# A decoder layer's opening reordered, and mixer weights stored as bf16 from the ring instead of converted from DRAM to DRAM

### What does this kernel compute?

```python
def reference(x, mem, positions, ...):          # x (8, 2048, 1024) f32
    h = x
    h = h + 0.5 * _swiglu(_rmsnorm(h, ffn1_norm), wg1, wu1, wd1)   # D_FF = 2816
    h = h + _mixer(h, mem, positions, ...)
    h = h + 0.5 * _swiglu(_rmsnorm(h, ffn2_norm), wg2, wu2, wd2)
    return _rmsnorm(h, final_norm)

def _rmsnorm(x, g):
    return x * rsqrt(mean(x * x, axis=-1) + EPS) * g

def _mixer(h, mem, ...):
    u = _rmsnorm(h, mix_norm)
    z = u @ w_in                       # one projection: latent attention, gated linear attention, cross-attention, gates
    ...                                # causal MLA (8 heads), chunked GLA (4 heads), attention into 256 memory tokens
    merged = gates[0] * o_mla + gates[1] * o_gla + gates[2] * o_x
    return merged @ w_out
```

### What does the change do?

The opening takes tiles 0, 1 and 2 through `xa`/`xo`/`xr` and raises the `gw` blocks from three to four; tile 2 has no VectorE summing any more. Tile 3's normalisation moves behind the memory projections, and its input is requested after `mo`. The DRAM-to-DRAM conversion is gone: when a mixer block of tile 0 has landed in its ring slot as bf16, SyncE's queue stores the slot to `wb`, and the next load into that slot waits for the store. The planner's seed 0 changes, and it sets its turn to 47 before the mixer.

```diff
 def ffn1_steps(pace):
-    x1 = []
+    ns = PARTS[0][1]
     for c in range(8):
         pace.all([("xa", 0, c), ("xo", 0, c)])
-        x1 += [("xa", 1, c), ("xo", 1, c)]
-    pace.all([("xr", 0), ("gw", 0, 0), ("gw", 1, 0)] + [("xn", 0, c) for c in range(8)] + [("gw", 2, 0)])
-    pace.all(x1 + [("xr", 1), ("gw", 0, 1), ("gw", 1, 1)] + [("xn", 1, c) for c in range(8)] + [("gw", 2, 1)])
-    down = [x for t in JOINT[1] for x in down_steps(1, 0, t)]
-    pace.weave([[("gu", 1, 3, 0), ("gu", 1, 3, 1)] + [("gu", 1, j, 2) for j in range(4)]], [norm_steps("x", 2)], [down])
+    pace.all([("xr", 0)] + [("gw", j, 0) for j in range(3)])
+    for c in range(8):
+        pace.all([("xa", 1, c), ("xo", 1, c)])
+    pace.all([("xr", 1), ("gw", 3, 0)])
+    x2 = [[("xa", 2, c), ("xo", 2, c)] for c in range(8)]
+    n, d = [[("xn", t, c) for c in range(8)] for t in range(2)], [down_steps(1, 0, t) for t in range(2)]
+    for x in [[("gw", 0, 1), ("gw", 1, 1)], *x2[0:4], [("gw", 2, 1)], *x2[4:8], [("xr", 2), ("gw", 3, 1)], n[0][0:4],
+              [("nm", "x", 2, c) for c in range(8)], d[0][0:4], [("gu", 1, 0, 2)]]:
+        pace.all(x)
+    pace.weave([[("gu", 1, j, 2) for j in range(1, ns)]], [n[0][4:8] + d[0][4:8] + n[1] + d[1]])
+    pace.all(down_steps(1, 0, 2))
     joint(pace, 1, side_steps())
...
-    o = [[("const",)], [], x3[0:2], x3[2:4], [], [], x3[4:6], x3[6:8], x3[8:9], *rope[0], x3[9:11], x3[11:13], *rope[1], x3[13:15], x3[15:17]]
-    o += [[("mq", i)] for i in range(4)] + [[("mo",)], [], [("mn",)], []]
-    o += [[("mk", h)] for h in range(4)] + [[("mv", a, b)] for a in range(2) for b in range(2)]
-    return o + rope[2] + rope[3]
+    o = [[("const",)], [], *rope[0], *rope[1]]
+    o += [[("mq", i), ("mq", i + 1)] for i in (0, 2)] + [[("mo",)], [], [("mn",)], []]
+    o += [[("mk", h), ("mk", h + 1)] for h in (0, 2)] + [[("mv", a, b) for b in range(2)] for a in range(2)]
+    o += [x for c in range(8) for x in ([x3[c]], [])[:1 + c % 2]]
+    return o + [[x3[8]], x3[9:11], x3[11:13], x3[13:15], x3[15:17]] + rope[2] + rope[3]
...
         if n >= NRING:
             engine, count = RELEASE[LOADS[n - NRING]]
             lane.wait_ge(done[engine], count)
+            if LOADS[n - NRING] in KEPT:
+                lane.wait_ge(slot_kept[n % NRING], 16 * KEPT[LOADS[n - NRING]])
...
                 if not from_f32(block):
-                    sp.wait_ge(converted, 16 * NMB)
                     b, n = MB[block[0], block[2]]
+                    kept = (block[0], 0, block[2])
+                    sp.wait_ge(slot_kept[PLACE[kept] % NRING], 16 * KEPT[kept])
                     ring_load(sp, e, block, ring[PLACE[block] % NRING][:, 0:n], wb_d[b][:, 0:n])
-            if s == ("gw", 2, 1):
-                sp.wait_ge(*after("a", s))
+            for block in LOAD_AFTER.get(s, ()):
+                if block in KEPT:
+                    b, n = MB[block[0], block[2]]
+                    sp.wait_ge(*landed(block))
+                    e.dma_start(out=wb_d[b][:, 0:n], in_=ring[PLACE[block] % NRING][:, 0:n]).then_inc(slot_kept[PLACE[block] % NRING], 16)
+            if s == ("xn", 1, 7):
+                sp.wait_ge(*after("n", ("xn", 0, 7)))
+                sp.wait_ge(*after("a", ("gw", 3, 1)))
                 e.dma_start(out=X[4][:, 0:256], in_=wa2_d).then_inc(wa2_in, 16)
+            if s == ("const",):
+                for i in range(4):
+                    e.dma_start(out=M[:, i, :], in_=mem_d[i]).then_inc(mem_in, 16)
+            if s == ("mo",):
                 for c in range(4):
                     x3_load(c)
-            if s == ("on", "x", 3):
-                for i in range(4):
-                    e.dma_start(out=M[:, i, :], in_=mem_d[i]).then_inc(mem_in, 16)
...
-        todo = list(range(NMB))
-
-        def convert():
-
-            for b in todo[:1]:
-                cols = next(c for (i, c) in MB.values() if i == b)
-                e.dma_start(out=wb_d[b][:, 0:cols], in_=wm_d[b][:, 0:cols]).then_inc(converted, 16)
-            del todo[:1]
...
             f32_load(block)
-            if n >= 9:
-                convert()
-            if n >= 14 and n % 2:
-                convert()
...
+KEPT = {}
+for _i, _b in enumerate(LOADS):
+    if _b[:1] + _b[2:] in MB and _b[1] == 0:
+        KEPT[_b] = 1 + sum(PLACE[_x] % NRING == _i % NRING for _x in KEPT)
```

More of the change, by code:

```diff
@@ L209, with root_step @@
 COLUMN, ACT_OP, TABLE_LOAD = 0.2155, 0.62, 1.3
+def root_step(w, t):
+    return ("xr", t) if (w, t) == ("x", 2) else ("on", w, t)
 def operations(step):
     k = step[0]
+    if k == "xa":
+        return "cS" if step[1] < 2 else "c"
     if k in ("kv", "uv", "gv"):
@@ L241, in needs @@
     if k == "nm":
-        return [("on", *step[1:3])]
+        return [root_step(*step[1:3])]
     if k == "ls":
@@ L261, in needs @@
         base, ns = (PARTS if k == "dn" else WIDE)[step[2]]
-        return [("gu" if k == "dn" else "gx", t, base + ns - 1, i)] + ({("dx", 1, 3): [("nm", "u", 1, 7)], ("dx", 2, 1): [("nm", "z", 0, 7), ("nm", "n", 1, 7)],
+        s0 = k == "dn" and t == 1 and step[2] == 0 and i < 2
+        return [("gw", 3, i) if s0 else ("gu" if k == "dn" else "gx", t, base + ns - 1, i)] + ({("dx", 1, 3): [("nm", "u", 1, 7)], ("dx", 2, 1): [("nm", "z", 0, 7), ("nm", "n", 1, 7)],
                                                                                                  ("dn", 2, 2): [("nm", "z", 1, 7)]}.get((k, t, i), []))
@@ L308 @@
          ("dn", 2, 0, 0, 2): (("nm", "z", 1, 7), 14.0), ("kv", 3, 3): (("gx", 2, ND - 1, 0), 6.0)}
+ARRIVAL = {("xa", 0): 8.0, ("gw", 0, 0): 13.0, ("xa", 1): 25.0, ("xa", 2): 40.0}
 NEVER = 1e9
@@ L364, in begin @@
             t = max(t, self.ready.get(n, NEVER))
+        t = max(t, ARRIVAL.get(s[:3], 0.0))
         if s in DELAY:
@@ L443 @@
 SEGMENT = 40
-SEEDS = (725, 812, 0, 433, 157, 950, 727, 214, 0, 649, 881, 961, 568, 0,
+SEEDS = (0, 812, 0, 433, 157, 950, 727, 214, 0, 649, 881, 961, 568, 0,
           0, 0, 0, 0, 231, 0, 0, 0, 0, 0, 0, 0, 0, 0, 0, 0, 0, 283, 163, 446, 527, 0, 794, 659, 0)
@@ L466, in mixer_steps @@
     g, d, n = closing_runs(1, "u", CLOSING)
+    pace.turn = 47
     first = [r[:m] for r, m in ((low, 28), (gated, 11), (cross, 8))]
@@ L517, in finishes @@
     if k == "xa":
-        return {"act": ("q",), "dve": ("x",)}
+        return {"act": ("q",), "dve": ("x",)} if step[1] < 2 else {"act": ("q",)}
     if k == "xo":
@@ L863, in build_program @@
     slot_in = {q: [semaphore(f"{q}_slot_in{i}") for i in range(NRING)] for q in ("pool", "sp")}
-    converted = semaphore("converted")
+    slot_kept = [semaphore(f"slot_kept{i}") for i in range(NRING)]
     spilled = [semaphore(f"spilled{t}") for t in range(NT)]
@@ L1080, in tensor @@
                 for j in range(ns):
-                    pe.wait_ge(*after("a", ("gw" if f == 1 and t < 2 and base + j < 3 else "gu",
-                                            *(() if f == 1 and t < 2 and base + j < 3 else (f,)), base + j, t)))
+                    pe.wait_ge(*after("a", ("gw", j, t) if f == 1 and t < 2 and not part else ("gu", f, base + j, t)))
                     i = e.matmul(ps(s, "y"), lhsT=w[j], rhs=a_at(f, t, j), start=j == 0, stop=j == ns - 1)
@@ L1331, in scalar @@
                 act.wait_ge(*after("o", ("xo", s[1], 7)))
-                inverse_root(s, X[4 + s[1]][:], ps(("xo", s[1], 0), "n"))
+                inverse_root(s, X[(4, 5, 8)[s[1]]][:], ps(("xo", s[1], 0), "n"))
             elif k == "gw":
@@ L1348, in scalar @@
                 if (w, t) == ("x", 3):
+                    act.wait_ge(*after("n7", ("mn",)))
                     act.wait_ge(xs_in[c % 4], 16 * (1 + c // 4))
@@ L1371, in scalar @@
                 act.wait_ge(mem_in, 64)
-                act.wait_ge(*after("o", ("nm", "x", 3, 7)))
+                act.wait_ge(*after("o", ("nm", "x", 2, 7)))
                 e.activation(out=half(X[6 + i // 2][:], i % 2), in_=M[:, i, :], func=AF.Square, scale=D ** -0.5).then_inc(ACT, 1)
@@ L1571, in vector @@
                 t, c = s[1:]
+                if t == 2:
+                    continue
                 dve.wait_ge(x_in[t][c // 2], 16)
@@ L1636, in vector @@
                 w, t, c = s[1:]
-                dve.wait_ge(*after("r", ("on", w, t)))
+                dve.wait_ge(*after("r", root_step(w, t)))
                 if (w, t) == ("x", 3):
@@ L1653, in vector @@
                 dve.wait_ge(wa2_in, 16)
-                dve.wait_ge(*after("a", ("gw", 2, 1)))
+                dve.wait_ge(*after("a", ("gw", 3, 1)))
                 for i in range(3):
@@ L1992, in gpsimd @@
         for n, block in enumerate(first):
-            if n == 3:
+            if n == 4:
                 pool.wait_ge(x_in[1][2], 16)
@@ L2022, in gpsimd @@
                     f32_load(block)
-                    if block[0] in ("gx", "dx"):
-                        convert()
             if s[:3] == ("dn", 1, len(PARTS) - 1) and s[3] % 2 and s[4]:
@@ L2105 @@
```

(2 more changed lines are left out.)

### What does the profiler show before the change?

The page is one execution under the profiler, slowest core; times in us unless marked ns, Lnnn a source line. Parts: engine busy times, 40 slices in busy tenths (PEclk is TensorE's granted clock), DMA queues, the critical chain, the costliest instruction groups (busy, mean ns, idle before and its releaser), DMA issues.

```text
span 1737.8 us, 25678 instructions; the slowest of 8 cores (1723.8 to 1737.8 us)
## 1 busy us (share of the span) xinstructions
PE 1624.0 (93%) x7641; PEld 734.7 (42%) x7641; DVE 944.9 (54%) x1611; ACT 723.7 (42%) x1177; POOL 183.7 (11%) x337
## 2 busy tenths in 40 slices
PE   5893999999899999899999999999999989999996
PEld 2341445444344444344444444444444434444443
DVE  4742743666575545864546765444755544543336
ACT  3311212115545622668623547742478852201113
POOL 1010111101111111101001011001100000010000
PEclk9996999999999999999999999999999999999999
DMA  9297889985987889664359667446952355464432
GB/s 207 57 129 148 128 126 129 123 120 123 206 141 114 133 130 177 129 136 107 104 160 220 143 139 199 92 131 171 218 111 54 92 182 158 72 95 78 77 50 97
DMA packets 72933, 226.17 MB, mean 130 GB/s; under 512 B 8608, under 2 KB 12960, under 8 KB 72352
## 3 DMA queue, kind: packets, MB, share of 16 engines
q0 software_dynamic: 45024, 145.97, 50.8%
q1 hardware_dynamic: 27776, 78.56, 14.1%
HBM read 330.60 MB, written 35.39 MB: 211 GB/s over the span
## 4 chain that ended last, share of the span: by engine, by line
PE 82%; DMA 6%; issue 4%; DVE 4%; ACT 3%; DVEq 0%; POOL 0%; ACTq 0%; SPq 0%; POOLq 0%
PE ps_all L1072 30%; PE ps_all L1045 25%; PE ps_all L1083 10%; PE ps_all L1093 6%; DMA X<-x 4%; PE ps_all L1181 3%; PE ps_all L1168 3%; PE ps_all L1189 2%; DMA ring<-wm 1%; DVE X L1546 1%; DVE oa L1546 1%; DVE hS L1549 1%; ACT L1306 1%; DMA ring<-f1g 0%; ACT X L1306 0%
## 5 line engine op out<-in xcount | busy, mean ns | idle before, releaser
L1045 PE MATMUL ps_all<-nt,ring 128*128 128x512 bf16 x1344 | 319.2, 384 | 4.1 <-DMA ring<-wm 3.2
L1072 PE MATMUL ps_all<-nt,ring 128*128 128x512 bf16 x1408 | 311.2, 379 | 0.8 <-DVE oa L1546 0.5
L1072 PE MATMUL ps_all<-B,ring 128*128 128x512 bf16 x1312 | 293.1, 381 | 5.4 <-DVE B L1549 4.4
L1549 DVE SCALAR_TENSOR_TENSOR hS<-ps_all,hS 128x512 f32<-128x512 f32 (+1 forms) x312 | 204.1, 675 | 53.1 <-PE ps_all L1083 18.5
L1072 PEld LDWEIGHTS ps_all<-nt,ring 128*128 128x128 bf16 x1408 | 137.2, 98 | 166.1 <-issue 2.8
L1339 ACT ACTIVATE F<-ps_all 128x512 f32<-128x512 f32 x104 | 61.8, 594 | 337.1 <-PE ps_all L1072 328.1
L1045 PEld LDWEIGHTS ps_all<-nt,ring 128*128 128x128 bf16 x1344 | 132.3, 99 | 163.3 <-issue 11.9
L1083 PE MATMUL ps_all<-oa,ring 128*128 128x512 bf16 x848 | 191.8, 386 | 5.8 <-DVE oa L1546 5.8
L1072 PEld LDWEIGHTS ps_all<-B,ring 128*128 128x128 bf16 x1312 | 128.2, 98 | 162.0 <-issue 12.8
L1546 DVE TENSOR_TENSOR oa<-F,ps_all 128x512 bf16<-128x512 f32 x104 | 71.3, 686 | 205.0 <-PE ps_all L1072 185.1
L1448 ACT ACTIVATE P<-ps_all 128x512 bf16<-128x512 f32 (+1 forms) x288 | 148.4, 578 | 48.8 <-PE ps_all L1168 47.7
(11 more groups left out here) (211 smaller groups left out, 1598.0 us busy)
## 6 DMA issues: line engine op xcount, KB each, us to landing
ring<-wb SPq DMA_DIRECT2D x84, 512.0 KB, 4.5
ring<-f2g POOLq DMA_DIRECT2D x66, 512.0 KB, 6.2
ring<-f1g POOLq DMA_DIRECT2D x44, 512.0 KB, 9.2
wb<-wm POOLq DMA_DIRECT2D x28, 512.0 KB, 19.3
ring<-wm POOLq DMA_DIRECT2D x28, 512.0 KB, 7.8
ring<-f2d POOLq DMA_DIRECT2D x28, 384.0 KB, 5.5
ring<-wb SPq DMA_DIRECT2D x36, 256.0 KB, 3.1
outT<-hS SPq DMA_DIRECT2D x16, 512.0 KB, 3.1
```

Source lines behind the costliest of these rows:

```text
L1045: i = e.matmul(out, lhsT=w[:, k, col:col + 128], rhs=source(k), start=k == 0, stop=k == nk - 1)
L1072: i = e.matmul(ps(s, name), lhsT=w[:, o + c, :], rhs=source, start=c == 0, stop=c == 7)
L1549: return e.scalar_tensor_tensor(out=out, in0=in0, scalar=scalar, in1=in1, op0=op0, op1=op1)
```

### What were the times without the change?

| what | before |
|---|---|
| time, median of 3 runs | 1744.09 us (1743.14 to 1745.88) |
| time of the profiled execution | 1739.1 us |
| its span, slowest core | 1737.8 us (cores 1723.8 to 1737.8) |
| TensorE (PE) busy | 1624.0 us, 93% of the span |
| VectorE (DVE), ScalarE (ACT) busy | 944.9 us, 723.7 us |
| GpSimd's queue (software, q0) | 145.97 MB, 50.8% of 16 engines |
| SyncE's queue (hardware, q1) | 78.56 MB, 14.1% of 16 engines |
| HBM read, written | 330.60 MB, 35.39 MB |

### What was predicted before the run?

TensorE was taken to bound the kernel, 1624.0 of 1737.8 us busy. The terms -27.9 - 2 - 3 + 8 gave about -25, from 1744.1 to 1719 us, range 1701 to 1734.

### What happened to the run time?

Change in run time: -0.77%.

| what | before | after |
|---|---|---|
| time, median | 1743.62 us (4 runs) | 1730.9 us (4 runs) |
| ratio, 95% interval | | 0.9923 (0.9903 to 0.9942) |
| time of the profiled execution | 1739.1 us | 1731.19 us |
| its span, slowest core | 1737.8 us | 1730.2 us |
| mixer opens (norm sum of tile 0) | 398.9 us | 365.2 us |

The change made the kernel faster by 12.7 us, where 25 us were forecast. All ratios here leave out the executions in which the cores of one die showed a lower clock and a longer time (one of the four after), so for some experiments they are told instead of a median. The two traces differ by 7.9 us only (1739.1 and 1731.19 us), because the profiled execution of before was faster than each of the four timed ones (1742.64 to 1745.88 us); where the other 4.8 us went no trace shows.

The account below looks back on a forecast made before the run.

Parts of the forecast that it names:

- The wait of 27.9 us for tile 3's input: Before the mixer, TensorE's ones-matmul for tile 3 waits for VectorE and that tile's input; all 27.9 us were to go.
- 2 us for the granted clock: In the stretch of tile 3's wait the granted clock was 0.69; about 2 us were to be gained.
- 3 us of the opening: Tile 2 loses its VectorE summing and most of a 3.8 us wait, against 8 added ones-matmuls; 3 us gain.
- The stores: Forty stores, 17.8 MB, between 400 and 700 us ask about 55 us of engines with 50 us free; 8 us added.
- The rival: First mixer tile turns transfer-bound, slots wait for their stores, all 55 us reach TensorE: 1766 us; slower was given 0.04.

### Why the forecast had the way right and twice the size

The kernel became 12.7 us faster (ratio 0.9923, 0.9903 to 0.9942); 25 us were forecast. The time lies inside the stated range of 1701 to 1734 us, near its upper end, and in part by luck: the traces show a gain of about 8 us, from 1743.6 us to about 1736 us, and no trace shows where the other 4.8 us went.

**Main cause.** The change takes about 34 us out of the time before the mixer and gives back about 27 us in the mixer's first tile, because the stores of the bf16 copy fill the DMA engines just where the f32 weight loads need them. On the slowest cores the mixer opens at 365.2 us instead of 398.9 us, but the stretch from there to the end of tile 3's own feed-forward half takes 336.6 us instead of 309.8 us (medians of the eight cores: 31 us out and 25 us back). With the stores taken out, that stretch takes 311.9 us and the kernel 1709.31 us; with stores of the same bytes from another place in SBUF, which no ring slot waits for, it takes 337.6 us again.

**The wait of 27.9 us for tile 3's input** was forecast to go, with 2 us for the granted clock and 3 us of the opening, 32.9 us in all. 33.7 us went. That the sums agree so closely is luck, since the parts differ: between 87 us and the mixer TensorE's idle time fell by 27 to 29 us and its busy time by 5 to 7 us, at a granted clock of 1.00 instead of 0.95. The opening gave next to nothing: by 87 us TensorE had done 238 weight loads before and 246 after, and 7 of the 8 are matmuls by ones that the change adds there.

**Who took it away.** The forecast put the gain down to both parts, conversions gone and consumers later. The runs part them. The old order without conversions opens the mixer at 361.2 us and takes about 1704 us. The new order with conversions opens it at 383.7 us and takes 0.9919 of the time before. So the reordering is worth about 15 us as long as conversions run, and nothing without them: the new order without either copy takes 1709.31 us, no less than the old one.

**The stores** are the term that was sized too small. Their own price was near the forecast: 55 us of 16 engines from 3.1 us per MB, and 49.7 us measured. The forecast set this against 50 us that the queues leave idle, and let 8 us come through. 24.7 us came through, half of the price (336.6 - 311.9). Two things were left out; they are told as medians of the eight cores. First, the slowing of the transfers that were there already was put at nothing. With the stores GpSimd's queue took 11 us more of the engines for the same loads (257.4 against 246.2 us), so about 60 us were asked for where 49 us were idle. Second, the idle time could not be used to its end: with the engines 96% busy, 14 us of the stretch still stayed idle. The 11 us that did not fit and the 14 us make up the 25 us by which the stretch grew. This is a sum and not an experiment: no run shows why those 14 us stay, nor whether the engines or the DRAM behind them set the pace. The f32 mixer loads landed in 10.8 us instead of 7.4 us, and TensorE's waits for them were 25.7 us after the change against 8.6 us before.

The Trainium skill says on the page "DMA: Bandwidth & Descriptors", section "Issuing engines are not separate DMA queues", that transfers started by different engines run on the same 16 DMA engines and interleave. The trace agrees: stores on SyncE's queue, with no slot waiting for them, took the landing of the f32 mixer loads on GpSimd's queue from 7.4 us without stores to 11.5 us.

**The rival** in which the slot's wait for its own store holds up the ring, 1766 us, did not come. Its first half did: the two queues fill 94 to 97% of the engines in that stretch, by core, and the loss appears as waits for weights. But the wait for the slot isn't what is at work: with the wait kept and the stores cut to 4 KB the kernel took 1709.79 us, as without stores. Those stores held a slot for 5.8 us instead of 9.5 us, and a hold of 9.5 us without its bytes wasn't tried; but the loss stays whole when the bytes go out and no slot is held (337.6 us against 336.6 us for the stretch).

**The swap of copies by itself gained nothing.** In the new order the kernel takes 0.9919 of the time before with the conversions and 0.9923 with the stores, against 0.9818 with neither. The stores take less engine time than the conversions did, 49.7 us on their own queue; with the conversions in the new order GpSimd's queue takes 167 us more than without (51.5% of 1729.9 us less 42.4% of 1707.6 us), slowed loads included. But the stores stand in the busier stretch: without either copy the engines are 82% busy in the mixer's first tile and 41% between 87 us and the mixer.

### What carries over to other kernels?

Price a moved transfer where it lands: put its engine time, and what it adds to that of the transfers beside it, against the idle time of that stretch, and don't count on the last of that idle time. Here the stretch was over 80% full, 60 us were asked of 49 us idle, and 14 us stayed idle all the same. When a wait names a small transfer, look at what shares its engines before moving its consumer: here the traffic was the cause, and the new order only hid it. Two changes made together should be run apart, since here the reordering was worth nothing once the conversions were gone.

### What did the runs show of the hardware that was not expected?

- A bf16 copy from DRAM to DRAM on SyncE's queue cost more than a store of the same bytes from SBUF: its queue took 87 us against 63.4 us, the f32 loads landed in 16.7 us instead of 10.8 us, and the kernel took 1.0206 of the time before.
- A store of 4 KB out of SBUF took 5.8 us to land between 400 and 700 us, against 9.5 us for one of 512 KB, so cutting a store to less than a hundredth of its bytes saved 3.7 us of its landing, with the engines less busy as well (85.5% against 96.6%).
- Between 400 and 700 us the changed kernel moved 56.7 MB with the 16 engines at 96.6%, and the kernel before moved 45.1 MB at 83.5%: 26% more bytes for 13 points more of their time. A store took 2.8 us of the engines per MB (49.7 us for 17.8 MB), while GpSimd's queue, mostly f32 loads that are cast to bf16, took 5.8 us per MB written (240.9 us for 41.69 MB without the stores).
